# A hybrid decoder layer on eight cores: residual load over the projections' arrays, causal mask on VectorE, an unevenly cut end

## Chip, cores and metric

The kernel runs on the 8 cores of one Trainium2 chip. Core 2b + j works on batch element b; of its 32 query blocks of 128 tokens it owns the 16 with parity j, 2048 tokens. No core talks to another. The metric is the time of the slowest core in microseconds, median of the runs. In the text TensorE is PE in the rows, VectorE is DVE, ScalarE is ACT, GpSimd is POOL, SyncE is SP.

## The reference

```python
h = rmsnorm(x, norm_mix_g); q, k, v, lru_u, lru_g = split(h @ w_in)      # D_MODEL 1024, five parts of 512
attn = diff_attention(q, k, v)       # 4 heads, two softmax maps of width 64 per head, v of width 128, ALiBi,
                                     # s = where(dist >= 0, s - slope*dist, -inf); p = softmax0 - lam*softmax1
u = causal_depthwise_conv(lru_u)     # width 4
lru = rg_lru(u, gates) * gelu(lru_g) # a = exp(8 r log_sigmoid(L)), mult = sqrt(1 - a^2), linear scan over tokens
x = x + concat(attn, lru) @ w_out
x = x + square(relu(rmsnorm(x) @ w_up)) @ w_down                         # D_FF 4096
return rmsnorm(x, final_g)           # x: (4, 4096, 1024) float32
```

## The kernel before

**Layout.** Everything is held with features on the partitions. The sequence is cut into eight chunks c of 512 tokens. Per chunk TensorE projects 16 groups of eight matmuls: v (4), k (4), u (4), q (2), g (2). A group is two halves, "a" and "b", of four matmuls of 512 columns (eight of 256 for q and g), and fills one PSUM bank. DVE or ACT empties the bank (`kev`, `vev`, `qev`, `uev`, `gev`). Only three banks, F0 to F2, serve all such groups (NF = 3); the gates of the recurrence (`z`), the transposes of the heads (`tp`), the sums of squares (`st`, `mst`) and the broadcasts of a norm (`bc`, `mbc`) use the same three.

**Recurrence.** For each chunk and each of four channel groups: POOL's first tap (`tap`), three DVE steps of the convolution (`conv`), a copy to bf16 (`ucb`), two gate matmuls, two Tanh (`tz`), an Exp (`ae`), POOL's square `W`, DVE's `iu`. Then ACT does one Sqrt and one Gelu for the whole chunk (`sg`, each with its own table load), POOL multiplies (`bx`), DVE scans (`sc`) and POOL mixes into LM (`mx`).

**Attention.** A unit n is one step of 256 keys for two query blocks of one head: scores S(n) (four matmuls of 128 columns into one of three S banks), exp by ACT into PT[n % 6] (bf16, 128x512), values PV(n) (four matmuls into O). Head h of chunk pair p is item i = 4p + h; its last unit is the one on the diagonal (32 such units among 544). It gets its causal mask by a fifth matmul, identity times a table of 0 and -30000, into the S bank (line 783). After PV of the last unit DVE makes the difference of the two maps (`t1`, lines 1117 to 1123), which frees O, then `t2`, POOL's power `pt`, `ab`, a transpose and `te`.

**MLP.** Owned tokens are two halves f of 1024, each two tiles tt of 512. For each: W_out in eight groups (`wo`), whose sums with the residual (`woe`, line 1161) stay in X1[f]; POOL's product with the gain (`hm`); four rounds of W_up (`up`, DVE `upr`, ACT Square `upa`) and W_down (`dn`, `dne`); then the final norm: ACT squares blocks 0 to 3 and 4 to 7 (`sx`, line 915), `mst`, `mms`, POOL's power (`mpw`), `md4`, `mbc`, `mrb`, eight results `y` on DVE (line 1203), and two stores `yd` of four blocks each. Weight sets S = 0 to 17 stream into two buffers WS by DMA from POOL (`ws`, two parts each). X1[0] is the array X10, X1[1] lies over K. The first half of the residual is loaded by SP (`xr`, line 1441) when the recurrence is done.

**Order.** One Python planner (`Plan.run`) simulates all engines with a fixed duration and a priority for each item and writes the order of every engine; each engine then runs its list in order, with semaphores. Groups of `wo`, `up` and `dn` of f = 0 have the lowest priority and fill TensorE between attention steps. Where the planner sees TensorE idle for over 0.8 us it puts dummy matmuls (`fill`, `warm`) of 128 columns; in front of a half "a" these stand behind the wait for its bank.

**Memory.** Arrays of the projections (`sA`) and of the MLP (`sB`) share the same space, in the order of their lines. Before the change X10 lay over RI, W, UC and UB, which the recurrence uses to its end.

Of the kernel before, what the change touches and what calls it, by code (L numbers as in the profile page):

```python
# [198 lines left out]

NORMS = [(f, w, tt) for f in range(2) for w in range(2) for tt in range(2)]  # L200


def make_plan():
# [116 lines left out]
    for n, (p, h, u) in enumerate(UNITS):  # L320
        i = 4 * p + h
        P.add("PE", ("S", n), 0.44 if is_diag(n) else 0.226, 1, [("qp", i)] +
# [6 lines left out]
        P.add("PE", ("PV", n), 0.228, 0, [("ex", n), ("vone", 0)] + vs +  # L329
# [12 lines left out]

    for f in range(2):
        for tt in range(2):
            P.add("SP", ("xr", f, tt), 0.1, 0, lru_done if f == 0 else [("S", NU - 1), ("PV", NU - 1)])
# [28 lines left out]
        for w in range(2):  # L374
            for tt in range(2):
                q = norm_seq(f, w, tt)
                for hh in range(2):
                    src = [("woe", f, tt, 4 * hh + x) if w == 0 else ("dne", f, 3, tt, 4 * hh + x) for x in range(4)]
                    old = [("F", ("mst",) + NORMS[q - 1], "ab"[hh])] if q else lru_done
                    P.add("ACT", ("sx", f, w, tt, hh), 1.8, 1.1, src + old)  # L380
# [9 lines left out]
        for tt in range(2):  # L390
            for n in range(8):
                P.add("DVE", ("y", f, tt, n), 0.67, 0.6, [("mrb", f, 1, tt), ("sx", f, 1, tt, n // 4)])
            for hh in range(2):
                P.add("SP", ("yd", f, tt, hh), 0.1, 0, [("y", f, tt, 4 * hh + x) for x in range(4)])
                P.add("DQ", ("ydd", f, tt, hh), 5.0, 0, [("yd", f, tt, hh)])
# [32 lines left out]
def build_program(debug=False):  # L428
# [21 lines left out]
    with ExitStack() as es:  # L450
# [44 lines left out]
        with ExitStack() as sA:  # L495
            WIN = [sb(f"WIN{g}", [128, 8, 512], BF, sA) for g in range(5)]
            X = [sb(f"X{i}", [128, 8, 512], BF, sA) for i in range(2)]
            RI = sb("RI", [128, 8, 512], F32, sA)
# [4 lines left out]
            SQ = sb("SQ", [128, 4, 512], BF, sA)  # L503
            RB = [sb(f"RB{i}", [128, 512], F32, sA) for i in range(2)]
# [4 lines left out]
        with ExitStack() as sB:  # L509
            WS = [sb(f"WS{i}", [128, 8, 1024], BF, sB) for i in range(2)]  # L510
            R = [sb(f"R{i}", [128, 512], F32, sB) for i in range(NR)]
            D4M = sb("D4M", [128, 4, 128], F32, sB)
            HM0 = sb("HM0", [128, 2, 8, 512], BF, sB)
            X10 = sb("X10", [128, 2, 8, 512], F32, sB)
# [21 lines left out]
        ident, negm = idb[:, 0:128], idb[:, 128:256]  # L536
# [6 lines left out]
        def act_place(f, j, tt):  # L543
# [23 lines left out]
        s_wcp, s_xcp, s_pw, s_ucb, s_W, s_bx, s_mx, s_pt, s_hm, s_mpw, s_tap, s_cpool, s_ones = (sem(n) for n in (  # L567
            "s_wcp", "s_xcp", "s_pw", "s_ucb", "s_W", "s_bx", "s_mx", "s_pt", "s_hm", "s_mpw", "s_tap", "s_cpool", "s_ones"))
# [38 lines left out]
        def pe_program(e):  # L607
# [39 lines left out]
            def squares(B, src, half, c0):  # L647

                for s in range(4):
                    for c in range(4):  # L650
                        ins = e.matmul(B[:, s:s + 1], lhsT=src[:, c0 + c, s * 128:(s + 1) * 128],  # L651
                                       rhs=ones_bf[:, 0:1], start=(half == "a" and s == 0 and c == 0),
                                       stop=(half == "b" and s == 3 and c == 3))
# [19 lines left out]
            def filler(g, half):  # L673
# [6 lines left out]
                if kind == "st":  # L680
# [3 lines left out]
                    ins = squares(B, SQ, half, 0)  # L684
                    if half == "a":
                        ins.then_inc(s_sta, 1)
                elif kind == "mst":
                    f, v, tt = g[1:]
                    w.wait_ge(s_sx, count["sx", f, v, tt, 0 if half == "a" else 1])
                    ins = squares(B, SQX, half, 0 if half == "a" else 4)  # L690
# [73 lines left out]
            def scores(n):  # L764
# [20 lines left out]
                ins.then_inc(s_s, 1)  # L785

            def values(n):
# [3 lines left out]
                w.wait_ge(s_ex, n + 1)  # L791
                if n == first[i] and i > 0:
                    w.wait_ge(s_o, count["t1", i - 1])
# [26 lines left out]
        def act_program(e):  # L820
# [82 lines left out]
            def row_squares(f, v, tt, hh):  # L903
                for x in range(4):
                    dne_or_woe(w, f, 3 if v else -1, tt, 4 * hh + x)
# [5 lines left out]
                elif hh == 0:  # L911
# [3 lines left out]
                e.activation(out=SQX[:, 4 * hh:4 * hh + 4, :], in_=X1[f][:, tt, 4 * hh:4 * hh + 4, :],  # L915
# [50 lines left out]
        def dve_program(e):  # L966
# [109 lines left out]

            def first_row():
# [128 lines left out]
            for n, key in enumerate(order["DVE"]):  # L1206
# [23 lines left out]
                elif kind == "iu":  # L1230
                    gated(*a)
                elif kind == "fl":
# [29 lines left out]
        def pool_program(e):  # L1262
# [97 lines left out]
            def gained(f, tt, n):  # L1360
                w.wait_ge(s_woe, count["woe", f, tt, n])
                if f:
                    w.wait_ge(s_pv, NU)
                e.tensor_scalar(out=HM[f][:, tt, n, :], in0=X1[f][:, tt, n, :], scalar1=pcol(PC_GMLP + n), scalar2=1.0,
                                op0=ALU.mult, op1=ALU.mult).then_inc(s_hm, 1)

            def slices(Sx, part):
                w.wait_ge(s_f, f_upto(set_before(Sx)))
                e.dma_start(out=WS[Sx % 2][:, 4 * part:4 * part + 4, :],  # L1369
                            in_=wml[Sx % 9][:, 4 * part:4 * part + 4, :]).then_inc(d_ws[Sx % 2], 16)  # L1370

# [7 lines left out]
            for key in order["POOL"]:  # L1379
# [29 lines left out]
                elif kind == "mpw":  # L1409
                    row_root(*a)  # L1410


        def sp_program(e):
            w = Lane(e)
            for key in order["SP"]:
# [16 lines left out]
                elif kind == "xr":  # L1432
                    f, tt = a
                    if f == 0:
                        w.wait_ge(s_mx, total["POOL", "mx"])
                        w.wait_ge(s_car, total["DVE", "car"])
                        w.wait_ge(s_ucb, total["POOL", "ucb"])
# [4 lines left out]
                elif kind == "yd":  # L1442
                    f, tt, hh = a
                    w.wait_ge(s_y, upto([("y", f, tt, 4 * hh + x) for x in range(4)]))
# [124 lines left out]
```

## Time and profile before

| | |
|---|---|
| runs | 1128.66, 1129.1 and 1222.91 us, median 1129.1 |
| the profiled execution | 1126.27 us; span of the slowest core 1125.2 us (others 1118.2 to 1123.4) |
| TensorE busy | 1077.7 us, 96% of the span, 9178 matmuls |
| VectorE busy | 598.4 us, 53% |
| ScalarE busy | 622.7 us, 55% |
| GpSimd busy | 273.7 us, 24% |
| mean granted clock, slowest core | 0.987 |
| chain that ended last | PE 75%, DVE 10%, DMA 6%, issue 5%, ACT 2% |

The projections run up to about 491 us of the span, interleaved with attention, which ends at about 644 us; then the MLP runs alone. A matmul's record is longer than the time it keeps TensorE, so that neighbours overlap: TensorE's pace is read from starts and counts. A granted clock of 1.00 is 2.4 GHz, 0.50 is 1.2 GHz.

### The profile page before, as it was taken

What the parts mean: (1) busy time and instruction counts of PE and PEld (TensorE: products, weight loads), DVE (VectorE), ACT (ScalarE), POOL (GpSimd) and SP (SyncE); (2) the same over time, 40 slices, a digit from 0 to 9 for tenths busy, and PEclk for the clock granted to TensorE, in tenths of its full rate; (3) what the DMA queues carried; (4) which work ended last, traced back from release to release, by engine and by line L of the source; (5) the groups of instructions that cost most, each with busy time, mean ns of one, the idle gap of its engine ahead of it and who ended that gap; (6) DMA issues with size and microseconds to landing.
All of it is one profiled execution on the core that took longest, in us unless ns stands there. A gap on an engine that the chain in (4) does not pass through costs nothing.

```text
span 1125.2 us, 25573 instructions; the slowest of 8 cores (1118.2 to 1125.2 us)
## 1 busy us (share of the span) xinstructions
PE 1077.7 (96%) x9178; PEld 666.7 (59%) x9178; DVE 598.4 (53%) x1147; ACT 622.7 (55%) x924; POOL 273.7 (24%) x358
## 2 busy tenths in 40 slices
PE   9988989899999999998999999999999999999995
PEld 7555557577768576867777744444444544444443
DVE  3587868777767556664332343344347343333435
ACT  4558488898999889799889703030322311121221
POOL 2444354554444334234220000000005100000000
PEclk9999899999999999998999999999999999999998
DMA  9820020220110200444003084444448444444403
GB/s 279 266 39 2 8 32 6 35 39 2 15 25 3 39 2 1 77 77 150 3 10 69 11 216 75 75 75 75 75 75 225 75 76 76 75 75 75 75 1 150
DMA packets 11066, 77.69 MB, mean 69 GB/s; under 512 B 1216, under 2 KB 1216, under 8 KB 3008
## 3 DMA queue, kind: packets, MB, share of 16 engines
q0 software_dynamic: 7056, 44.31, 22.2%
q1 hardware_dynamic: 3744, 31.46, 8.1%
q8 instruction: 77, 1.26, 0.5%
q14 instruction: 45, 0.37, 0.1%
q10 hardware_dynamic: 144, 0.29, 0.1%
HBM read 111.97 MB, written 8.39 MB: 107 GB/s over the span
## 4 chain that ended last, share of the span: by engine, by line
PE 75%; DVE 10%; DMA 6%; issue 5%; ACT 2%; POOL 1%; DVEq 0%; SPq 0%; POOLq 0%; ACTq 0%
PE F L658 51%; PE O L801 9%; PE S L780 8%; DVE UC L1067 3%; PE F L725 2%; DMA V<-win 2%; DMA X<-xb 2%; DMA K<-win 2%; PE F L651 1%; DVE OC L1119 1%; PE F L731 1%; DVE UB L1057 1%; DVE JK L1133 1%; PE F L699 1%; DVE K L1203 1%
## 5 line engine op out<-in xcount | busy, mean ns | idle before, releaser
L900 ACT ACTIVATE PT<-S,CST 128x512 bf16<-128x512 f32 x512 | 325.5, 696 | 44.5 <-PE S L780 40.7
L801 PE MATMUL O<-V,PT 128*128 128x129 bf16 x2176 | 213.1, 222 | 8.3 <-ACT PT L900 5.5
L780 PE MATMUL S<-QP,K 128*128 128x128 bf16 x2176 | 210.9, 221 | 0.9 <-ACT PT L900 0.4
L801 PEld LDWEIGHTS O<-V,PT 128*128 128x128 bf16 x2176 | 153.4, 99 | 54.2 <-issue 20.4
L1171 DVE SCALAR_TENSOR_TENSOR R<-F,RBM 128x512 f32<-128x512 f32 x128 | 88.3, 691 | 148.3 <-PE F L658 148.0
L936 ACT ACTIVATE AM<-R 128x512 bf16<-128x512 f32 x64 | 40.2, 629 | 226.3 <-DVE R L1171 226.3
L780 PEld LDWEIGHTS S<-QP,K 128*128 128x128 bf16 x2176 | 147.1, 99 | 16.0 <-issue 5.7
L658 PE MATMUL F<-AM,WS 128*128 128x512 bf16 x640 | 154.1, 379 | 1.7 <-DVE X L1179 1.2
L658 PE MATMUL F<-LM,WS 128*128 128x512 bf16 x640 | 154.4, 379 | 0.0
L658 PE MATMUL F<-X,WIN 128*128 128x512 bf16 x512 | 130.9, 386 | 3.9 <-DVE K L1022 2.1
L658 PE MATMUL F<-HM,WS 128*128 128x512 bf16 x512 | 115.6, 379 | 0.0
L658 PE MATMUL F<-V,WS 128*128 128x512 bf16 x512 | 112.5, 379 | 0.0
L658 PEld LDWEIGHTS F<-AM,WS 128*128 128x128 bf16 x640 | 60.9, 98 | 73.7 <-issue 6.7
L658 PEld LDWEIGHTS F<-LM,WS 128*128 128x128 bf16 x640 | 61.8, 98 | 71.7 <-issue 1.1
L1369 POOL DMA_DIRECT2D WS<-wml x36 | 19.8, 551 | 342.1 <-PE F L658 342.0
L1067 DVE SCALAR_TENSOR_TENSOR UC<-UB,CST,UC 128x512 f32<-128x512 f32 x96 | 80.2, 835 | 17.1 <-POOL UC L1315 9.7
L658 PEld LDWEIGHTS F<-V,WS 128*128 128x128 bf16 x512 | 50.1, 98 | 60.5 <-issue 0.6
L658 PEld LDWEIGHTS F<-HM,WS 128*128 128x128 bf16 x512 | 49.0, 98 | 54.1
L936 ACT ACTIVATE LM<-R 128x512 bf16<-128x512 f32 x64 | 40.2, 629 | 69.6 <-DVE R L1171 69.6
L1179 DVE TENSOR_TENSOR X<-F,X 128x512 f32<-128x512 f32 x64 | 44.2, 691 | 60.6 <-PE F L658 56.5
L1179 DVE TENSOR_TENSOR K<-F,K 128x512 f32<-128x512 f32 x64 | 44.2, 691 | 60.0 <-PE F L658 57.1
L658 PEld LDWEIGHTS F<-X,WIN 128*128 128x128 bf16 x512 | 46.6, 99 | 46.3 <-issue 10.4
(124 smaller groups left out, 1259.0 us busy)
## 6 DMA issues: line engine op xcount, KB each, us to landing
WS<-wml POOLq DMA_DIRECT2D x36, 1024.0 KB, 14.0
X<-xb POOLq DMA_DIRECT2D x12, 512.0 KB, 8.0
K<-win SPq DMA_DIRECT2D x4, 1024.0 KB, 18.9
X<-xo SPq DMA_DIRECT2D x2, 2048.0 KB, 13.0
K<-xo SPq DMA_DIRECT2D x2, 2048.0 KB, 14.7
yT<-X SPq DMA_DIRECT2D x4, 1024.0 KB, 6.7
yT<-K SPq DMA_DIRECT2D x4, 1024.0 KB, 3.9
RI<-xb SPq DMA_DIRECT2D x2, 1024.0 KB, 9.9
```

Source lines behind the costliest of these rows:

```text
L651: ins = e.matmul(B[:, s:s + 1], lhsT=src[:, c0 + c, s * 128:(s + 1) * 128], rhs=ones_bf[:, 0:1], start=(half == "a" and s == 0 and c == 0) ...
L658: ins = e.matmul(B, lhsT=lhs(c), rhs=rhs(c), start=(c == 0), stop=(c == 7))
L699: ins = e.matmul(B[:], lhsT=ones_f[:], rhs=D4M[:].rearrange("p s t -> p (s t)"), start=True, stop=True)
L725: ins = e.matmul(B[:, y * 256:(y + 1) * 256], lhsT=WIN[wi][:, j, b0:b0 + 128], rhs=own(XC[:, j, :]), start=(j == 0), stop=(j == 7))
L780: ins = e.matmul(B[:, c0:c0 + 128], lhsT=kT, rhs=Qp[:, q0:q0 + 128], start=(x == 0 and m == 0), stop=(x == 1 and m == 1 and not is_diag(n)))
L801: ins = e.matmul(O[:, m, o0:o0 + 129], lhsT=Pt[:, p0:p0 + 128], rhs=V[:, kb, h, :], start=(u == 0 and x == 0), stop=(x == 1 and is_diag(n)))
L900: ins = e.activation(out=Pt[:], in_=B[:], func=AF.Exp, bias=BT[:, col:col + 1], scale=0.125)
L936: e.activation(out=act_place(f, n, tt), in_=R[q % NR][:], func=AF.Square).then_inc(s_upa, 1)
L1067: ins = e.scalar_tensor_tensor(out=o[:], in0=u[:, 1 + k:513 + k], scalar=pcol(PC_CW + cg * 4 + k), in1=o[:], op0=ALU.mult, op1=ALU.add)
L1171: e.scalar_tensor_tensor(out=R[q % NR][:], in0=F[bank["up", f, k, tt, n]][:], scalar=0.0, in1=RBM[tt][:], op0=ALU.max, op1=ALU.mult).then_ ...
L1179: e.tensor_tensor(out=X1[f][:, tt, n, :], in0=F[bank["dn", f, k, tt, n]][:], in1=X1[f][:, tt, n, :], op=ALU.add).then_inc(s_dne, 1)
L1369: e.dma_start(out=WS[Sx % 2][:, 4 * part:4 * part + 4, :], in_=wml[Sx % 9][:, 4 * part:4 * part + 4, :]).then_inc(d_ws[Sx % 2], 16)
```

## The change

It has three parts.

1. *Mask.* The fifth matmul of diagonal units is gone. The table in `consts` now holds 0 above the diagonal and 3.0e38 elsewhere, and DVE takes the minimum of PT and this table in place (`mk`, 128x512 bf16) after the exp; PV of that unit waits for it.
2. *Residual, first half.* SQ and RB move up in `sA`; X10 and HM0 move up in `sB`. X10[0] now lies over WIN4 and X0, X10[1] over X1, SQ and RB. SP loads the first tile when the groups of chunks 6 and 7 are projected, the second when chunk 7 is also read out of its banks. The gain products `hm` of f = 0 (HM0 now lies over RI) wait for the end of the recurrence on POOL.
3. *The end.* For the last norm (f = w = 1) the squares are cut into six and two blocks. In the last tile POOL makes results 1, 3 and 5 in two steps (`yg`: times the gain; `y`: times the norm), DVE the other five, and the store is four transfers of two blocks.

```diff
@@ planner
+            P.add("DVE", ("mk", n), 0.3, 0.1, [("ex", n)])
+        P.add("PE", ("PV", n), 0.228, 0, [("mk" if is_diag(n) else "ex", n), ("vone", 0)] + vs +
...
-            P.add("SP", ("xr", f, tt), 0.1, 0, lru_done if f == 0 else [("S", NU - 1), ("PV", NU - 1)])
+            P.add("SP", ("xr", f, tt), 0.1, 0, x10_free[tt] if f == 0 else [("S", NU - 1), ("PV", NU - 1)])
...
-                P.add("POOL", ("hm", f, tt, n), 0.85, 1, [("woe", f, tt, n)])
+                P.add("POOL", ("hm", f, tt, n), 0.85, 1, [("woe", f, tt, n)] + (lru_done if f == 0 else []))
@@ TensorE
-                                       start=(x == 0 and m == 0), stop=(x == 1 and m == 1 and not is_diag(n)))
-                if is_diag(n):
-                    ins = e.matmul(B[:], lhsT=ident, rhs=negm.unsqueeze(1).to_broadcast([128, 4, 128]), start=False,
-                                   stop=True)
+                                       start=(x == 0 and m == 0), stop=(x == 1 and m == 1))
...
+                if is_diag(n):
+                    w.wait_ge(s_mk, count["mk", n])
@@ DVE
+            def mask(n):
+                Pt = PT[n % NPT]
+                w.wait_ge(d_const, 16)
+                w.wait_ge(s_ex, n + 1)
+                P3 = Pt[:].rearrange("p (a t) -> p a t", a=4)
+                e.tensor_tensor(out=P3, in0=P3, in1=keep.unsqueeze(1).to_broadcast([128, 4, 128]),
+                                op=ALU.min).then_inc(s_mk, 1)
@@ POOL
+            def final_gain(f, tt, n):
+                w.wait_ge(s_sx, count["sx", f, 1, tt, sq_part(f, 1, n)])
+                w.wait_ge(s_dne, count["dne", f, 3, tt, n])
+                e.tensor_scalar(out=X1[f][:, tt, n, :], in0=X1[f][:, tt, n, :], scalar1=pcol(PC_GFIN + n), scalar2=1.0,
+                                op0=ALU.mult, op1=ALU.mult).then_inc(s_yg, 1)
+            def final(f, tt, n):
+                w.wait_ge(s_mrb, count["mrb", f, 1, tt])
+                w.wait_ge(s_yg, count["yg", f, tt, n])
+                e.tensor_tensor(out=X1[f][:, tt, n, :], in0=X1[f][:, tt, n, :], in1=RBM[tt][:],
+                                op=ALU.mult).then_inc(s_yp, 1)
@@ SP
-                        w.wait_ge(s_mx, total["POOL", "mx"])
-                        w.wait_ge(s_car, total["DVE", "car"])
-                        w.wait_ge(s_ucb, total["POOL", "ucb"])
+                        w.wait_ge(s_f, f_upto(groups_of(6) + groups_of(7) + [("st", 7)]))
+                        w.wait_ge(s_sq, total["ACT", "sq"])
...
+                    size = 8 // y_parts(f, tt)
+                    blocks = range(part * size, (part + 1) * size)
```

The planner is run again with these items, so nearly every row of every engine moves. Three places:

TensorE before the change, at the Sqrt and Gelu of chunk 7. The last row but three, on PT3, is the value step of the first unit whose exp comes behind Gelu; the rows on WS0 are halves of W_out groups.

```order
L658 MATMUL F1<-AM,WS0 128x512 x4
L801 MATMUL O<-V,PT1 128x129 x4
L780 MATMUL S1<-QP2,K 128x128 x4
L801 MATMUL O<-V,PT2 128x129 x4
L780 MATMUL S2<-QP2,K 128x128 x4
L658 MATMUL F1<-LM,WS0 128x512 x4
L801 MATMUL O<-V,PT3 128x129 x4
L780 MATMUL S0<-QP2,K 128x128 x4
L780 MATMUL S1<-QP2,K 128x128 x4
L801 MATMUL O<-V,PT4 128x129 x4
```

TensorE after the change, at the same place; here the first value step whose exp comes behind Gelu is the last row, on PT0. F2 and F1 hold W_out blocks 3 and 4, and held blocks 0 and 1 before.

```order
L693 MATMUL F0<-AM,WS0 128x512 x4
L835 MATMUL O<-V,PT4 128x129 x4
L693 MATMUL F0<-LM,WS0 128x512 x4
L835 MATMUL O<-V,PT5 128x129 x4
L699 MATMUL F2<-ones_bf 128x128 x22
L693 MATMUL F2<-AM,WS0 128x512 x4
L693 MATMUL F1<-AM,WS0 128x512 x4
L693 MATMUL F2<-LM,WS0 128x512 x4
L693 MATMUL F1<-LM,WS0 128x512 x4
L835 MATMUL O<-V,PT0 128x129 x4
```

Before, one half group stood right ahead of that value step and the next W_out group came 33 units later; now five halves and 22 dummy matmuls stand there.

DVE before the change, from the last scans of the recurrence (L1090) to the first sums with the residual (L1161).

```order
L1090 SCALAR_TENSOR_TENSOR RI<-RI,CAR 128x512 x4
L1095 COPY CAR<-RI 128x4
L1104 COPY QP2<-AM 64x256
L1105 COPY QP2<-AM 64x256
L1117 RECIPROCAL RL<-O 128x4
L1119 TENSOR_SCALAR OC0<-O,RL,nlam 128x128 x2
L1123 SCALAR_TENSOR_TENSOR OC0<-O,RL,OC0 128x128 x2
L1133 SCALAR_TENSOR_TENSOR JK,SS<-OC0 128x128 x2
L1138 TENSOR_SCALAR SMT<-SS 128x2
L1147 TENSOR_SCALAR AB0<-OC0,PWT 128x128 x2
L1161 TENSOR_TENSOR X10<-F2,X10 128x512
```

DVE after the change: the sums (L1205) from the first on, with the scans (L1134) behind five of them, and the next mask (L1118).

```order
L1205 TENSOR_TENSOR X10<-F2,X10 128x512
L1205 TENSOR_TENSOR X10<-F1,X10 128x512
L1205 TENSOR_TENSOR X10<-F0,X10 128x512
L1205 TENSOR_TENSOR X10<-F2,X10 128x512
L1205 TENSOR_TENSOR X10<-F1,X10 128x512
L1134 SCALAR_TENSOR_TENSOR RI<-RI,CAR 128x512 x3
L1205 TENSOR_TENSOR X10<-F0,X10 128x512
L1134 SCALAR_TENSOR_TENSOR RI<-RI,CAR 128x512
L1139 COPY CAR<-RI 128x4
L1205 TENSOR_TENSOR X10<-F2,X10 128x512
L1148 COPY QP1<-AM 64x256
L1149 COPY QP1<-AM 64x256
```

The sums with the residual moved ahead of the scans.

DVE after the change, its last rows: sums of W_down (L1223, into K where X1[1] lies), results (L1247), the means and the diagonal of the last norm.

```order
L1223 TENSOR_TENSOR K<-F0,K 128x512
L1247 SCALAR_TENSOR_TENSOR K<-K,CST,RBM0 128x512 x2
L1223 TENSOR_TENSOR K<-F2,K 128x512
L1247 SCALAR_TENSOR_TENSOR K<-K,CST,RBM0 128x512 x2
L1231 TENSOR_SCALAR SM2<-F1 128x4
L1239 TENSOR_TENSOR D4M<-idf,RS2 128x512
L1247 SCALAR_TENSOR_TENSOR K<-K,CST,RBM1 128x512 x5
```

POOL after the change, its last rows: powers of the last two norms (L1438), gain products (L1424) and results (L1430).

```order
L1438 TENSOR_TENSOR RS2<-SM2,mhalf 128x4
L1424 TENSOR_SCALAR K<-K,CST 128x512 x3
L1438 TENSOR_TENSOR RS2<-SM2,mhalf 128x4
L1430 TENSOR_TENSOR K<-K,RBM1 128x512 x3
```

Before, DVE had the last two W_down sums next to each other, three results of the first tile behind them and eight of the second at the end; POOL ended with the two powers alone.

## Rows read from the trace of the kernel before

**Rows 1.** TensorE's timeline: start us, length us, engine, line, operation, out<-in, count.

```profile
491.77 0.38 PE L783 MATMUL S<-CST 128*128 128x512 bf16 x1
491.99 0.39 PE L801 MATMUL O<-V,PT 128*128 128x129 bf16 x4
```

**Rows 2.** The chain that ended last: start us, length us, what.

```profile
649.33 176.12 PE F L658 x816
```

**Rows 3.** Windows view: stretch, us, busy (instructions) per engine, PEclk, DMA share, GB/s.

```profile
60.00:130.00 70.00, 61.95 (x551) 40.66 (x549) 56.55 (x135) 45.77 (x67) 30.57 (x40) 0.95 0.10 17
...
495.00:500.00 5.00, 4.84 (x50) 3.28 (x49) 3.96 (x13) 4.79 (x9) 2.85 (x4) 1.00 0.98 182
...
510.00:515.00 5.00, 4.81 (x46) 4.84 (x47) 5.00 (x3) 3.94 (x8) 4.96 (x3) 0.50 0.00 0
515.00:520.00 5.00, 4.92 (x72) 4.20 (x71) 2.39 (x3) 4.96 (x9) 2.35 (x1) 0.96 0.00 0
520.00:525.00 5.00, 4.26 (x61) 3.43 (x59) 2.65 (x12) 5.00 (x10) 0.00 (x0) 1.00 0.73 216
525.00:530.00 5.00, 5.00 (x80) 4.38 (x76) 0.48 (x2) 5.00 (x10) 0.69 (x1) 1.00 0.92 321
530.00:650.00 120.00, 119.77 (x1416) 88.27 (x1414) 39.09 (x105) 100.38 (x162) 17.82 (x25) 1.00 0.17 43
```

**Rows 4.** ScalarE's timeline at the last chunk's Sqrt and Gelu.

```profile
502.40 1.28 ACT L883 ACT_TABLE_LOAD   x1
...
508.07 1.28 ACT L900 ACT_TABLE_LOAD   x1
```

**Rows 5.** TensorE's timeline behind Gelu; in brackets idle time before, and its releaser.

```profile
510.19 0.59 PE L801 MATMUL O<-V,PT 128*128 128x129 bf16 x4 [5.48 <-ACT PT L900]
```

**Rows 6.** SP's timeline, the load of the residual's first half.

```profile
519.89 2.81 SPq L1441 DMA_DIRECT2D X<-xo  x2
```

**Rows 7.** DVE's timeline, the first sums with the residual.

```profile
530.14 1.89 DVE L1161 TENSOR_TENSOR X<-F,X 128x512 f32<-128x512 f32 x3 [3.73 <-DMA X<-xo]
```

**Rows 8.** Groups by line and form: busy us, mean ns, idle before, releasers.

```profile
L1341 POOL TENSOR_TENSOR RI<-RI,W 128x512 f32<-128x512 f32 x32 | 46.0, 1462 | 37.1 <-ACT GB L885 37.1
...
L1090 DVE TENSOR_TENSOR_SCAN RI<-RI,CAR 128x512 f32<-128x512 f32 x28 | 40.6, 1469 | 8.0 <-POOL RI L1341 7.8
...
L1315 POOL TENSOR_SCALAR UC<-UB,CST 128x512 f32<-128x512 f32 x32 | 26.3, 823 | 64.3 <-DVE UB L1057 29.0 <-DVE RI L1074 18.4 <-ACT GB L885 9.4
...
L783 PE MATMUL S<-CST 128*128 128x512 bf16 x32 | 12.2, 381 | 0.0
...
L1161 DVE TENSOR_TENSOR X<-F,X 128x512 f32<-128x512 f32 x16 | 10.9, 690 | 29.6 <-PE F L658 25.9 <-DMA X<-xo 3.7
...
L1105 DVE COPY QP<-AM 64x256 bf16<-64x256 bf16 x32 | 9.0, 281 | 0.4
```

**Rows 9.** TensorE's timeline at the end of a head.

```profile
521.22 0.82 PE L801 MATMUL O<-V,PT 128*128 128x129 bf16 x8
...
524.11 0.62 PE L801 MATMUL O<-V,PT 128*128 128x129 bf16 x8 [0.18 <-DVE OC L1123]
```

**Rows 10.** DMA view, 486 to 540 us: issues, KB each, us to landing.

```profile
WS<-wml POOLq DMA_DIRECT2D x2, 1024.0 KB, 12.3
```

**Rows 11.** The timeline of all engines at the end.

```profile
1108.77 1.91 ACT L915 ACTIVATE SQX<-K 128x2048 bf16<-128x2048 f32 x1 [6.25 <-DVE K L1179]
...
1111.84 1.01 POOL L1377 TENSOR_TENSOR RS<-SM,mhalf 128x4 f32<-128x4 f32 x1 [14.41 <-DVE SM L1187]
...
1115.82 5.39 DVE L1203 SCALAR_TENSOR_TENSOR K<-K,CST,RBM 128x512 f32<-128x512 f32 x8 [2.18 <-ACT RBM L927]
```

**Rows 12.** The stores' line L1445 (yT), all eight of them.

```profile
DMA to landing us min/median/max: 3.9/4.8/15.1
```

**Rows 13.** The timeline of POOL's products and DVE's scans of the last chunk.

```profile
508.19 6.77 POOL L1341 TENSOR_TENSOR RI<-RI,W 128x512 f32<-128x512 f32 x4 [6.20 <-ACT GB L885]
...
509.63 7.59 DVE L1090 TENSOR_TENSOR_SCAN RI<-RI,CAR 128x512 f32<-128x512 f32 x4 [7.84 <-POOL RI L1341]
```

More of the change, by code:

```diff
@@ L197, in norm_seq, with cut, sq_part, y_engine @@
     return (f * 2 + w) * 2 + tt
+def cut(f, w):
+    return 6 if (f, w) == (1, 1) else 4
+def sq_part(f, w, n):
+    return 0 if n < cut(f, w) else 1
+def y_engine(f, tt, n):
+    return "POOL" if (f, tt) == (1, 1) and n in (1, 3, 5) else "DVE"
+def y_parts(f, tt):
+    return 4 if (f, tt) == (1, 1) else 2
 NORMS = [(f, w, tt) for f in range(2) for w in range(2) for tt in range(2)]
@@ L377, in make_plan @@
                 for hh in range(2):
[L378 to L380 removed]
+                    blocks = [n for n in range(8) if sq_part(f, w, n) == hh]
+                    src = [("woe", f, tt, n) if w == 0 else ("dne", f, 3, tt, n) for n in blocks]
+                    same = q and cut(f, w) == cut(*NORMS[q - 1][:2])
+                    old = [("F", ("mst",) + NORMS[q - 1], "ab"[hh] if same else "b")] if q else lru_done
+                    P.add("ACT", ("sx", f, w, tt, hh), 0.1 + 0.43 * len(blocks), 1.1, src + old)
                 group(("mst", f, w, tt), 0.82, 2, [("sx", f, w, tt, 0)], [("sx", f, w, tt, 1)])
@@ L391, in make_plan @@
             for n in range(8):
[L392 to L395, printed above, removed]
+                free = [("sx", f, 1, tt, sq_part(f, 1, n))]
+                if y_engine(f, tt, n) == "POOL":
+                    P.add("POOL", ("yg", f, tt, n), 0.72, 0.6, free)
+                    P.add("POOL", ("y", f, tt, n), 1.08, 0.5 + 0.01 * n, [("mrb", f, 1, tt), ("yg", f, tt, n)])
+                else:
+                    P.add("DVE", ("y", f, tt, n), 0.67, 0.6, [("mrb", f, 1, tt)] + free)
+            parts = y_parts(f, tt)
+            for part in range(parts):
+                P.add("SP", ("yd", f, tt, part), 0.1, 0, [("y", f, tt, part * 8 // parts + x) for x in range(8 // parts)])
+                P.add("DQ", ("ydd", f, tt, part), 10.0 / parts, 0, [("yd", f, tt, part)])
     P.time = P.run()
@@ L645, in read_out, with squares @@
                     w.wait_ge(s_mrb, count[("mrb",) + t[1:]])
-            def squares(B, src, half, c0):
+            def squares(B, src, half, blocks):
                 for s in range(4):
-                    for c in range(4):
-                        ins = e.matmul(B[:, s:s + 1], lhsT=src[:, c0 + c, s * 128:(s + 1) * 128],
+                    for c in blocks:
+                        ins = e.matmul(B[:, s:s + 1], lhsT=src[:, c, s * 128:(s + 1) * 128],
                                        rhs=ones_bf[:, 0:1], start=(half == "a" and s == 0 and c == 0),
-                                       stop=(half == "b" and s == 3 and c == 3))
+                                       stop=(half == "b" and s == 3 and c == blocks[-1]))
                 return ins
@@ L683, in filler @@
                     w.wait_ge(s_sq, count["sq", c, 0 if half == "a" else 1])
-                    ins = squares(B, SQ, half, 0)
+                    ins = squares(B, SQ, half, range(4))
                     if half == "a":
@@ L1363, in gained @@
                     w.wait_ge(s_pv, NU)
+                else:
+                    w.wait_ge(s_mx, total["POOL", "mx"])
+                    w.wait_ge(s_car, total["DVE", "car"])
                 e.tensor_scalar(out=HM[f][:, tt, n, :], in0=X1[f][:, tt, n, :], scalar1=pcol(PC_GMLP + n), scalar2=1.0,
@@ L1468, in _const_tables @@
     qq = np.arange(128)[None, :]
[L1469 removed]
+    tri = np.where(kk > qq, 0.0, 3.0e38).astype(np.float32)
     cbf = np.concatenate([ident, tri], axis=1).astype(bf)
```

58 lines of the change are left out of this document (38 added, 20 removed).

## The prediction

> **What bounds the kernel now.** I read the windows view first: the granted clock and the count of TensorE instructions in each stretch, since a busy share near 100% hides slack here (neighbouring matmuls overlap in the records). One score or value step is four matmuls, 0.22 to 0.23 us from start to start, and the mask matmul takes the same 0.22 us slot [rows 1]; a 512-column matmul costs 176.12 / 816 = 0.216 us, a half group of four 0.86 us [rows 2]. So one matmul of a step is 0.056 us. In the end of attention (530 to 650 us) TensorE is never idle at full clock [rows 3]: it sets the pace there, and in the dense MLP after it. Two places are worse. In 60 to 130 us it is idle for 8 of 70 us, the clock is 0.95, and DVE is busy for 56.6 us [rows 3]. And at the last chunk's Sqrt and Gelu, ScalarE is away from 502.40 until its exps resume behind the table load at 508.07 + 1.28 = 509.35, 6.95 us [rows 4], and TensorE stands still for 5.48 us [rows 5]. The granted clock is 0.50 (1.2 GHz) in the next 5 us, and 46 matmuls are begun where 72 and 80 are in later stretches [rows 3].
>
> What this place loses, from the counts [rows 3]: idle 5.48; in 510 to 515 us 46 x 0.056 = 2.6 us of full-clock work in 4.8 us, 2.2 lost; in 515 to 530 us (72 + 61 + 80) x 0.056 = 11.9 us of work in 15, 3.1 lost, with ScalarE busy 5.00 of 5 in two of the three. Sum 10.8 us. The reason is in the DMA and DVE rows: the residual's first half is issued at 519.89, after the recurrence, and the first W_out result waits for it until 530.14 [rows 6, 7]. Until then there is next to no other matmul work to put between the attention steps.
>
> **The change, part by part.** (1) *Mask.* 32 mask matmuls leave TensorE [rows 8], 32 x 0.22 = 7.0 us of slots. Twelve of them belong to the first chunks, which run before about 200 us, where slack and DVE, not TensorE, pace the kernel; I count those as nothing and the other 20 as 20 x 0.22 = -4.4 us (bounds 0 and -7.0). DVE gets 32 operations of 128x512 bf16, an operation that this trace does not show. Bounds: above 0.69 us (the same shape with float32 from PSUM), below 0.28 (a copy of 64x256 bf16) [rows 8]. I take 0.4, since the operands are bf16 in SBUF as in the copy: 12.8 us in all, of which 12 x 0.4 = 4.8 fall where DVE is busy for 81% of the time [rows 3]. About a fifth of that, +1.0 us, I let show. The Trainium skill ("VectorE: DVE Perf Modes", The perf-mode tier table, and the fixed 151 cycles of The TRN2 errata) gives bf16 tensor_tensor two elements per cycle, an estimate of 0.42 us; by it the sum would stay. The mask also puts itself between exp and value matmul in the last unit of every head, whose result the output chain waits for. At a head's end that chain takes from the last value step begun at 521.22 to the next at 524.11, of which TensorE counted only 0.18 as a wait for DVE [rows 9]. The mask adds about 0.4 + two handoffs of 0.15 = 0.7 us; six PT buffers and other matmuls cover it, so 0 here. Uncovered it would be 32 x 0.7 = 22 us (rival C).
>
> (2) *The residual's first half.* X10 now lies over WIN4, X0, X1, SQ and RB, free once chunk 7 is projected, so the load is issued behind the last g group instead of after the recurrence. The order of TensorE shows what is gained: behind the last unit before Gelu there was no group left, now five half groups stand there, the last four in a row, 5 x 0.86 = 4.3 us. But the third of those half groups beyond the three banks, block 3, needs a bank that only the sum with the residual frees. From the last g group to it TensorE has 18 steps, six halves, two gates and one transpose: 18 x 0.225 + 6 x 0.86 + 0.43 + 0.11 = 9.8 us. The transfer, alone on the queues, took 530.14 - 519.89 = 10.25 us [rows 6, 7]. It now shares them with the second weight set: in the old run those two loads took 12.3 us to land, with a DMA share of 0.98 in 495 to 500 us [rows 3, 10]. In the new order 11 steps, four g halves and two gates stand between their release and the residual's, 11 x 0.225 + 4 x 0.86 + 0.43 = 6.3 us, so the residual shares for the other 6 us and loses 3: it lands at 13 us, the first sum frees the bank at 14. Bounds: 10.25 + 0.9 = 11.2 and, waiting for all of the weights, 17. So TensorE waits 14 - 9.8 = 4.2 us here (1.4 to 7), then runs 22 dummy matmuls of 128 columns that the planner set there (22 x 0.056 = 1.2 us, pure cost behind the wait), then 3.5 us of real work, after which the exps are back. Half-clock time I put at 0 to 2.2, taken 1. New loss 4.2 + 1.2 + 1.0 = 6.4 instead of 10.8: **-4.4 us** (-8 to 0). What TensorE does in the hole is W_out work that is missing later, so the gain stays. POOL's gain products of f = 0 now wait for the recurrence; they did so before through the residual, and the up groups come late enough.
>
> (3) *The end.* Old chain: the last squares 1108.77 + 1.91, power at 1111.84, results from 1115.82 for 5.39 us, then a 1024 KB store that lands after 3.9 us at best [rows 11, 12]. The squares of blocks 6 and 7 alone, two blocks instead of four, lie between half of 1.91 and all of it; nearer to half, 1.05: -0.9. Against it, the first part has six blocks (1.5 x 1.91 = 2.9 us) and starts only after block 5, so that ScalarE is free about as late as block 7 is summed, and DVE now has two results of the first half in front of that sum: +0.4. POOL must do three gain products (0.82 each [rows 8]) before the power: they start after the long squares and hold the power back 0 to 1.0 us, taken +0.5. Results: five on DVE (5 x 0.67 = 3.4) beside three on POOL (1.46 each = 4.4 [rows 8]). They do not run side by side freely: POOL's four products and DVE's four scans, both reading two arrays in SBUF, took 6.77 and 7.59 us in one stretch of 9.03 [rows 13], where their means over all of the kernel (1.46 and 1.47 [rows 8]) add up to 11.7: an overlap that leaves 77%. The eight results take 3.4 + 4.4 = 7.8 us one behind the other, 6.0 at 77%, instead of 5.4: +0.6. The last store has 512 KB: between 3.9 (nothing gained) and 1.95 (half), taken 2.5, -1.4. Sum -0.9 + 0.4 + 0.5 + 0.6 - 1.4 = **-0.8 us** (-3 to +2). Were the two to exclude each other wholly, the split would cost 7.8 - 5.4 = 2.4 us in place of 0.6 and the time would be 1122.3; I give that a third of the forecast's chance, since 77% lies nearer to exclusion than to free overlap (50%). The Trainium skill ("SBUF — State Buffer", Who interferes with whom) states just this rule, that a DVE instruction with two SBUF inputs and a GpSimd one that reads SBUF block each other; by it this part of the change speaks against itself.
>
> Sum: -4.4 + 1.0 - 4.4 - 0.8 = -8.6 us. The whole order is laid anew, with ten more dummy matmuls (0.6 us, of which 1.2 are counted above), so the early stretch may move by some us either way; no row gives it a sign. The span is 1125.2 in a profiled execution of 1126.3; 1126.3 - 8.6 = 1117.7. The runs' median is 1129.1, 2.8 above that execution: 1129.1 - 8.6 = **1120.5**.
>
> **Rivals.** A, *the residual lands too late to help* (20%): the transfer waits for all of the weights (17 us), TensorE stands 7 us in front of block 3, the clock falls as it did, and the loss is 7 + 1.2 + 2.2 = 10.4, as before. Left are the masks and the end: 1129.1 - 4.4 + 1.0 - 0.4 - 0.8 = 1124.5. For it: 0.98 DMA share [rows 3]. Against: two queues share.
> B, *everything counts* (17%): all 32 slots (-7.0), the hole filled up to the dummies (10.8 - 2.6 = -8.2), the end at its bound (-3): 1111. For it: TensorE sets the pace after 530 us. Against: the overlap of 77% [rows 13] and the early stretch.
> C, *slower: the mask's wait* (15%): DVE works in order, so a mask that waits for a late exp holds back bank evictions behind it, of which TensorE has three banks in flight; and each head's output chain is 0.7 us longer. It decides from 8.6 / 32 = 0.27 us uncovered per mask. At 0.5 uncovered: +16 - 8.6 makes 1136.5. For it: DVE busy 56.6 of 70 us early, and 524.11 already waits for DVE with no other work in between [rows 3, 9]. Against: that wait was 0.18 us.
> The forecast itself has 48%.
>
> **Numbers.** The range 1109 to 1132 takes in forecast, A, most of B and C's mild half, about 0.8. About 2%, 22.6 us, is what a measurement of this kernel can tell from no change. Faster than 1106.5 needs more than B: 4%. Slower than 1151.7 needs C uncovered in full (22 - 8.6 = +13.4 gives 1142.5) and an upset order on top: 4%. Within: 92%.
>
> **What would show it.** Mask operations near 0.4 us on DVE. No mask matmul. At the last Gelu, TensorE idle in front of the W_out group of block 3, with the first sum waiting for the residual's load, about 4 us, where 5.48 stood in front of the value step; more than 6 is A, under 1 is B. Waits of value steps for DVE's mask above 8 us in total would be C. At the end, DVE's and POOL's results stretching over 6 to 7 us, and the last store about 2.5. Wrong would be above all an early stretch that moves by more than 5 us, on which this sum is silent.

## The result and the profile after

| | before | after |
|---|---|---|
| median of five runs each, side by side | 1130.65 us | 1114.15 us |
| ratio, 95% interval | | 0.9864 [0.9852, 0.9876] |
| the profiled execution, span of its slowest core | 1126.27, 1125.2 us | 1115.07, 1113.5 us |
| spans of the eight cores | 1118.2 to 1125.2 us | 1102.3 to 1113.5 us |

The gain is 1.36 +- 0.12%, 15.4 us of the median before, where 8.6 were forecast: under 2%, and the time lies inside the range. Two of the five runs before (1222.91 and 1283.15 us) fell in a slower state, into which executions of most kernels here fall at times, so ratios and intervals here use the other, fast runs alone, while the times are medians of all. The sum behind the forecast is another matter: three terms were forecast, and most of the gain came from a fourth place, which it had left at 0. That the total came near is luck.

The page of the changed kernel, busy time of each engine and the chain that ended last by engine:

```profile
PE 1066.3 (96%) x9156; PEld 661.3 (59%) x9156; DVE 610.5 (55%) x1176; ACT 623.5 (56%) x924; POOL 275.7 (25%) x364
...
PE 85%; DVE 5%; DMA 3%; issue 3%; ACT 2%; POOL 1%; DVEq 0%; ACTq 0%; POOLq 0%; SPq 0%
```

TensorE's waits in the changed kernel (core 3): what is waited for, us in total, times, longest.

```profile
PE F L699 <- DVE X L1205: 8.0, 1, 8.0
PE O L835 <- DVE PT L1118: 5.7, 3, 4.2
PE F L772 <- DVE AB L1191: 2.9, 3, 2.3
PE F L686 <- ACT SQ L881: 2.6, 3, 1.6
```

and the same view of the kernel before (core 7):

```profile
PE F L651 <- ACT SQ L847: 5.5, 5, 2.4
PE F L737 <- DVE AB L1147: 5.5, 6, 2.0
PE O L801 <- ACT PT L900: 5.5, 1, 5.5
PE F L731 <- POOL UCB L1330: 3.0, 3, 2.0
```

Two new waits, for the residual's sum (8.0) and for the mask (5.7), stand against one old wait of 5.5 and smaller ones for the norms' squares and the heads' output.

**The early stretch.** ScalarE's timeline at chunk 7's Sqrt and Gelu, which stood at 502.40 and 508.07 [rows 4]:

```profile
478.99 1.28 ACT L917 ACT_TABLE_LOAD   x1
...
484.66 1.28 ACT L934 ACT_TABLE_LOAD   x1
```

Both stand 23.4 us earlier, and the last group of g 19.3 us (490.8 on core 7 before, 471.5 on core 3 after). Part of that is work put off (343 attention units instead of 364 stand in front of the last group of g), part is time won. The windows view, 200 to 300 us, core 0, of before:

```profile
200.00:300.00 100.00, 92.95 (x1076) 70.56 (x1087) 77.47 (x148) 88.94 (x133) 48.63 (x54) 1.00 0.07 12
```

and after:

```profile
200.00:300.00 100.00, 97.39 (x1127) 74.84 (x1141) 79.11 (x158) 90.52 (x141) 49.96 (x60) 1.00 0.08 14
```

In the same 100 us TensorE begins 51 matmuls more on this core, 31 to 76 on the eight. To read all stages alike I take from each stage's length what its matmuls need at full pace (counts by the starts in the trace; 0.216 us for 512 columns, 0.109 for 256, 0.056 for 128, 0.455 for the float32 broadcasts, 0.034 for the sums of squares). What is left is slack (dummies count as work), here in us, as the mean of the six cores whose records are complete:

| kernel | 0 to 200 us | 200 us to last group of g | from there to first W_up | rest | length from the start of the last W_down matmul | span |
|---|---|---|---|---|---|---|
| before | 26.9 | 17.1 | 12.9 | 2.6 | 17.7 | 1121.8 |
| after | 28.0 | 10.9 | 10.2 | 2.0 | 17.9 | 1107.6 |
| after's order, mask on TensorE | 23.7 | 6.6 | 10.0 | 1.5 | 17.9 | 1105.4 |
| before, one price changed | 17.4 | 10.7 | 13.0 | 2.3 | 17.7 | 1104.4 |
| changed, residual split | 28.8 | 10.6 | 3.4 | 1.2 | 18.6 | 1101.8 |

Mask slots apart, 1.1 us are lost up to 200 us, 6.2 are won from there to the last group of g, 2.7 behind it, none at the end.

**The mask.** Its group by form, and DVE's timeline where its longest wait stands:

```profile
L1118 DVE TENSOR_TENSOR PT<-PT,CST 128x512 bf16<-128x512 bf16 x32 | 15.4, 485 | 14.1 <-ACT PT L934 13.9
```

```profile
100.60 1.24 DVE L1148 COPY QP<-AM 64x256 bf16<-64x256 bf16 x1
101.86 1.21 DVE L1149 COPY QP<-AM 64x256 bf16<-64x256 bf16 x1
103.10 1.39 DVE L1118 TENSOR_TENSOR PT<-PT,CST 128x512 bf16<-128x512 bf16 x1
```

GpSimd's and TensorE's timelines there:

```profile
100.50 3.70 POOL L1387 TENSOR_TENSOR RI<-RI,W 128x512 f32<-128x512 f32 x3
```

```profile
104.63 0.59 PE L835 MATMUL O<-V,PT 128*128 128x129 bf16 x4 [4.19 <-DVE PT L1118]
```

A mask mostly takes 0.40 to 0.43 us (27 of 32). At 103.10 it takes 1.39, and the two copies ahead of it 1.24 and 1.21, though copies of this form had a mean of 0.28 [rows 8]. All three lie beside GpSimd's products of 100.50 to 104.20. That is no single case: on the eight cores the 298 such copies with GpSimd idle took 0.20 to 0.23 us each, and the 32 beside these products 0.43 to 1.25, mean 1.02. TensorE stands still meanwhile for 4.19 us.

**The residual.** SP's issue, DVE's first sum, and TensorE behind it:

```profile
471.86 2.23 SPq L1509 DMA_DIRECT2D X<-xo  x2
```

```profile
489.38 1.89 DVE L1205 TENSOR_TENSOR X<-F,X 128x512 f32<-128x512 f32 x3 [9.62 <-DMA X<-xo]
```

```profile
490.22 2.50 PE L699 MATMUL F<-ones_bf 128*128 128x128 bf16 x22 [7.96 <-DVE X L1205]
```

The DMA view of 455 to 500 us (KB each, us to landing), and the windows there:

```profile
X<-xo SPq DMA_DIRECT2D x2, 2048.0 KB, 18.9
WS<-wml POOLq DMA_DIRECT2D x2, 1024.0 KB, 15.9
```

```profile
480.00:485.00 5.00, 2.25 (x16) 1.13 (x15) 0.00 (x0) 4.95 (x5) 0.21 (x1) 1.00 1.00 223
485.00:490.00 5.00, 0.00 (x0) 0.00 (x0) 0.62 (x2) 2.79 (x4) 4.71 (x4) 0.52 0.97 364
490.00:495.00 5.00, 4.78 (x28) 3.21 (x29) 1.27 (x3) 0.00 (x0) 0.00 (x0) 0.50 0.54 229
```

The hole is where it was forecast, longer than forecast on this core: 7.96 us. On the eight cores it is 4.34 to 8.75, mean 6.4. The weights, issued at 465.62 (6.2 us ahead of the residual; 6.3 were forecast), land after 10.0 and 21.9 us instead of 12.3 [rows 10], the second, issued at 466.26, at 488.1. The residual's first tile is there at 489.3. So the loads share the transfer engines almost to the end of both, not for 6 us (before and after, the residual's second tile of 2 MB is asked for right behind the first as well); the windows from 470 to 490 have shares of 0.97 to 1.05. The granted clock falls to 0.52 and 0.50, as it did at the old hole [rows 3]: TensorE had stood still since 482.26. The 22 dummies run at half speed and take 2.3 us up to the start of the next matmul, and the 16 matmuls of the four half groups behind them 4.9 us, where 16 x 0.216 = 3.5 would do.

**The end**, all engines:

```profile
1094.77 3.71 ACT L950 ACTIVATE SQX<-K 128x3072 bf16<-128x3072 f32 x2 [4.94 <-DVE K L1223]
...
1097.77 2.59 POOL L1424 TENSOR_SCALAR K<-K,CST 128x512 f32<-128x512 f32 x3 [11.45 <-ACT SQX L950]
...
1099.08 0.16 DVE L1231 TENSOR_SCALAR SM<-F 128x4 f32<-128x4 f32 x1 [0.61 <-PE F L686]
1100.33 1.01 POOL L1438 TENSOR_TENSOR RS<-SM,mhalf 128x4 f32<-128x4 f32 x1
...
1104.28 4.60 POOL L1430 TENSOR_TENSOR K<-K,RBM 128x512 f32<-128x512 f32 x3 [2.94 <-ACT RBM L962]
1104.32 6.43 DVE L1247 SCALAR_TENSOR_TENSOR K<-K,CST,RBM 128x512 f32<-128x512 f32 x5 [2.18 <-ACT RBM L962]
```

The last squares take 1.05 us (mean of that form). The sum of squares is there at 1099.24, but the power begins only at 1100.33, when the third gain product is done. Eight results by two engines take 6.43 us, where DVE alone took 5.39 [rows 11]. Singly, DVE's three results beside GpSimd take 1.75 to 1.77 us each and the two behind it 0.74; GpSimd's take 1.26, 1.70 and 1.70.

### The profile page after: what moved, and what is told of

Its sections match the earlier page's. It is cut to its first block, busy times and chain, and to the rows that moved or that the text cites. A ratio compares the mean times of both kernels' runs of the same rounds, so it can differ in the third digit from the quotient of the medians.

```text
span 1113.5 us, 25652 instructions; the slowest of 8 cores (1102.3 to 1113.5 us)
## 1 busy us (share of the span) xinstructions
PE 1066.3 (96%) x9156; PEld 661.3 (59%) x9156; DVE 610.5 (55%) x1176; ACT 623.5 (56%) x924; POOL 275.7 (25%) x364
## 3 DMA queue, kind: packets, MB, share of 16 engines
q8 instruction: 77, 1.26, 0.5%
## 4 chain that ended last, share of the span: by engine, by line
PE 85%; DVE 5%; DMA 3%; issue 3%; ACT 2%; POOL 1%; DVEq 0%; ACTq 0%; POOLq 0%; SPq 0%
PE F L693 55%; PE O L835 10%; PE S L815 10%; PE F L760 4%; DMA X<-xb 2%; DMA X<-xo 2%; PE S L842 1%; PE F L686 1%; PE F L766 1%; PE F L699 1%; DVE UC L1102 1%; PE F L730 1%; PE F L734 1%; DVE AB L1191 1%; DVE K L1247 1%
## 5 line engine op out<-in xcount | busy, mean ns | idle before, releaser
L1223 DVE TENSOR_TENSOR X<-F,X 128x512 f32<-128x512 f32 x64 | 44.1, 691 | 72.2 <-PE F L693 68.0
L1223 DVE TENSOR_TENSOR K<-F,K 128x512 f32<-128x512 f32 x64 | 44.0, 691 | 59.1 <-PE F L693 55.6
```

Source lines behind the costliest of these rows:

```text
L1223: e.tensor_tensor(out=X1[f][:, tt, n, :], in0=F[bank["dn", f, k, tt, n]][:], in1=X1[f][:, tt, n, :], op=ALU.add).then_inc(s_dne, 1)
```

## The experiments

In each diff "-" is the kernel named. "Before" ran beside each; a ratio is always to it.

**1. Each part alone, and the mask back.** The first three are the kernel before with one part of the change, planned anew.

> The kernel before with the mask on DVE alone (residual and end as before), planned anew. By the prediction the mask is worth 3.4 us (4.4 of slots after 200 us, minus 1.0): 1127. By the rival that every slot counts, 7 us: 1123.5. By the rival that the new order of the projections' stretch is what brought most of the gain, 11 to 12 us: about 1119.

Measured: 1113.03 us, ratio 0.9872 [0.9849, 0.9894]. Nearly the whole gain.

> The kernel before with the earlier load of the residual's first half alone. By the prediction 4.4 us: 1126. The trace of the changed kernel shows 4.3 to 8.8 us of idle time in front of W_out block 3 instead of 5.5 in front of the value step, and no half clock behind it; by that, 2.7 us: 1128. If the transfer came too late to help (rival A), within 0.5 us of before.

Measured: 1124.1 us, 0.9969 [0.9957, 0.9981], -3.5 us; the hole is 6.2 us there on the slowest core. In the account of slack its stretch from the last group of g to the first W_up has 4.2 us less than before, and the two stretches ahead of it move by under 1 us: this gain lies where the part acts.

> The kernel before with the new end alone. By the prediction 0.8 us less. By full exclusion of DVE and POOL, as in the changed kernel's trace (results 6.4 us instead of 5.4, last store 2.6 instead of 3.9), 0.1 us more: no difference.

Measured: 1127.32 us, 0.9991 [0.9974, 1.0007]. Nothing clear of noise; -3 to +1 us.

The fourth keeps the order of every engine of the changed kernel, row by row, and does the mask on TensorE again (the table holds 0 and -30000 again, too):

```diff
-                                       start=(x == 0 and m == 0), stop=(x == 1 and m == 1))
+                                       start=(x == 0 and m == 0), stop=(x == 1 and m == 1 and not is_diag(n)))
+                if is_diag(n):
+                    ins = e.matmul(B[:], lhsT=ident, rhs=keep.unsqueeze(1).to_broadcast([128, 4, 128]), start=False,
+                                   stop=True)
...
-                if is_diag(n):
-                    w.wait_ge(s_mk, count["mk", n])
-                    mask(*a)
```

> The changed kernel with the order of every engine kept row by row, but the mask done by the fifth matmul again and no mask on DVE. If the masks' slots are what counts, 7 us more than the changed kernel: 1121. If they count only after 200 us, 4.4 more: 1118.5. If the new order itself brought the gain and the slots are hidden, less than 2 more: 1116. If the longer score step also delays exps in a chain, 9 or more.

Measured: 1111.65 us, 0.9854 [0.9828, 0.9879], the changed kernel's 0.9864 within the interval. 7.0 us of slots are back on TensorE, and 9.3 us of slack are gone (the four slack columns of the two rows add up to 51.1 and 41.8): the mask on DVE, as an operation, brings nothing that shows. By the two intervals it lies between 2 us won and 4 lost, and the 3.4 us that were forecast are outside. What brought the gain of "mask only" is then, for the greater part, the order that the planner lays once the mask is costed otherwise.

**2. The planner's number alone.** The kernel before, mask on TensorE, with one price changed in the planner:

```diff
-        P.add("PE", ("S", n), 0.44 if is_diag(n) else 0.226, 1, [("qp", i)] +
+        P.add("PE", ("S", n), 0.226, 1, [("qp", i)] +
```

> The kernel before; only the planner's price of a diagonal score step is 0.226 instead of 0.44, so that the same instructions run in another order (mask still a fifth matmul). If the change's gain comes from this one price, 13 us less than before: about 1115. If it comes from both new prices together or from chance, anything between 1115 and before.

Measured: 1111.52 us beside 1127.89, 0.9857 [0.9816, 0.9897], the gain of the whole change. No instruction of the calculation is added, removed or made shorter; the new plan has 24 dummy matmuls fewer (9154 matmuls, not 9178), 1.3 us at 0.056 each. Its table row shows where: 9.5 us less slack up to 200 us, 6.4 less up to the last group of g. The changed kernel has the second of these and nothing of the first, so the two orders are not alike, and that their totals agree is partly chance.

The counterpart keeps 0.44 and gives the plan a DVE item `mk` of 0.3 us that nobody executes:

> The kernel before; the planner alone counts with a mask of 0.3 us on DVE between exp and value step, which no engine executes (mask still a fifth matmul). If room for a DVE operation in the plan is what made the order good, 13 us less: about 1115. If not, within 5 us of before.

Measured: 1120.52 us, 0.9938 [0.9914, 0.9962].

Is 0.226 the truer price? A diagonal step with its mask takes 0.22 + 0.22 us [rows 1], so 0.44 was true and 0.226 is not. To see what any small new order does, a third price was moved that has nothing to do with it:

```diff
-            P.add("POOL", ("tap", c, cg), 0.72, 0.3, [("uev", c, cg)] + [("iu",) + t for t in two] +
+            P.add("POOL", ("tap", c, cg), 0.77, 0.3, [("uev", c, cg)] + [("iu",) + t for t in two] +
```

> The kernel before; only the planner's price of POOL's first tap is 0.77 instead of 0.72, which has nothing to do with the change and lays 1484 of TensorE's 2064 items anew. If orders of this kind differ by chance, it may move by 5 us or more either way; if the new order is good for a reason of its own, this one stays within 3 us of before.

Measured: 1131.53 us, 1.0045 [1.0024, 1.0066]. So three orders of the same work lie at -1.4%, -0.6% and +0.45% (the last two with 32 dummies fewer and 10 more, 1.8 and 0.6 us). Three are few, but enough to show that the order alone moves the time by more than any part of the edit, and here the true price was not the one that gave the better order.

**3. The mask's own cost.** The changed kernel in its order; each mask on DVE is done twice.

```diff
+                step(e.tensor_tensor(out=P3, in0=P3, in1=keep.unsqueeze(1).to_broadcast([128, 4, 128]), op=ALU.min))
```

> The changed kernel, same order on every engine; behind each of the 32 masks on DVE the same operation stands once more (the result is the same), and the value product waits for the second. It measures what the mask on DVE costs where it stands. 32 x 0.42 us = 13.4 us more of DVE's work. If DVE's idle time hides it all, the time stays at about 1114. If each mask stands on the path that the value product waits for, 32 x 0.42 = +13 us (1127). My theory, from the same-order run with the mask back on TensorE (its slots cost 7.0 us more, and waits and the rest took 9 us less): a part of the masks is on the path; +3 to +8 us, 1117 to 1122, with TensorE's waits for the mask of DVE rising from 5.7 us to 9 or more.

Measured: 1132.57 us, 1.0043 [1.0029, 1.0058], 18 to 20 us above the changed kernel (by medians and by ratios) and 10 above what I expected. Its waits:

```profile
PE O L835 <- DVE PT L1119: 17.2, 24, 4.7
```

TensorE now waits 24 times for a mask, not 3, and 11.5 us longer in all. The second masks took more than the 0.42 us that I counted, too: their group has a mean of 0.58, 18.6 us in all. DVE's idle time, 45% of the changed kernel's span, hides none of it. The value steps stand in the order with little between them and their mask, and DVE is in order: rival C's mechanism is there, and the first copy had just enough cover (3 waits).

**4. The end.** The changed kernel, all eight last results on DVE; cut and four stores stay.

```diff
-    return "POOL" if (f, tt) == (1, 1) and n in (1, 3, 5) else "DVE"
+    return "DVE"
```

> The changed kernel with all eight last results on DVE, still squares of six and two blocks and four stores. If DVE and POOL exclude each other (results 6.4 us, gain products 0.9 us in front of the power), the time from the last W_down group to the end falls from 17.9 to 16.0 us. If POOL's share had helped, it grows.

Measured: 1109.78 us, 0.9842 [0.9817, 0.9866]; the intervals of the two ratios touch, but the trace is plain. The end, from the start of the last W_down matmul, is 16.0 us long on the mean of the six cores instead of 17.9:

```profile
1096.70 1.01 POOL L1438 TENSOR_TENSOR RS<-SM,mhalf 128x4 f32<-128x4 f32 x1 [13.11 <-DVE SM L1231]
...
1100.68 5.39 DVE L1247 SCALAR_TENSOR_TENSOR K<-K,CST,RBM 128x512 f32<-128x512 f32 x8 [2.18 <-ACT RBM L962]
```

From the start of the last squares (1092.03 here, 1094.77 there) to the power it takes 4.67 us instead of 5.56, 0.9 less, and the results take 1.04 less. GpSimd's help cost 1.9 us; cut and smaller stores alone gain 1.7 (17.7 to 16.0).

**5. The hole.** The changed kernel, with the residual's first tile in two transfers: blocks 4 to 7 lie over X0, free once chunk 6 is projected, and are asked for then; blocks 0 to 3 come as before. W_out blocks 4 to 7 go first.

```diff
+    P.add("SP", ("xe", 0), 0.1, 0, [fin(g) for g in groups_of(6)] + [("sq", 6, 1)])
+    P.add("DQ", ("xed", 0), 5.0, 32.5, [("xe", 0)])
...
+                elif kind == "xe":
+                    w.wait_ge(s_f, f_upto(groups_of(6)))
+                    w.wait_ge(s_sq, count["sq", 6, 1])
+                    e.dma_start(out=X10[:, 0, 4:8], in_=xo[0, 0][:, 4:8]).then_inc(d_xe, 16)
```

> The changed kernel, with the residual's first tile in two transfers of 1 MB: blocks 4 to 7 land over the array that comes free with chunk 6, and are asked for then, blocks 0 to 3 after chunk 7 as before; W_out's blocks 4 to 7 are computed first. Planned anew. If the hole of 4 to 9 us ahead of the dummies is the landing of the 2 MB transfer issued after chunk 7 (my theory), it goes or falls under 2 us, and the stretch from the last group of the projections to the first W_up group has 4 to 6 us less beside its matmuls: about 1108 to 1110. The rival: the transfer engines are full there (shares near 1.0 at 470 to 490 us), so an earlier part only shifts the others (the MLP's weights land later, and the hole moves): 1112 to 1116. The new order of the list can move the early stretch by some us either way, which is read apart (0 to 400 us).

Measured: 1107.13 us, 0.9818 [0.9801, 0.9835]. TensorE's longest waits there (its DVE mask is L1123):

```profile
PE O L840 <- DVE PT L1123: 7.8, 4, 4.2
PE F L698 <- DVE AM L1077: 2.5, 1, 2.5
PE F L777 <- DVE AB L1196: 2.4, 3, 1.7
```

The wait for the residual's sum is gone, and the stretch from the last group of g to the first W_up has 3.4 us of slack instead of 10.2. The stretches before it keep theirs (39.4 and 38.9), so here the gain (0.46% by the ratios, 5 us; 7 by the medians) is no draw of the order. The hole was the landing of one 2 MB transfer. That it shares full engines did not matter once its first half had been asked for early: that half landed after 4.9 us, long before its use, and the other, 1 MB, still took 15.2 us to land (core 1) without a wait for it on TensorE.

**6. Together.** Mask on TensorE, price 0.226, residual over the projections' arrays, the end as in 4; and the same with the split of 5.

> A candidate that beats both: the mask stays the fifth matmul on TensorE, the planner's price of the diagonal score step is the short one (0.226), the residual's first half lands over the projections' arrays as in the change, the last results are all on DVE with the cut at 6 of 8 columns and four stores. If the parts add: 1127.9 - 16.4 (price alone) - 3.5 (residual alone) - 3.2 + 1.5 (the end with the results on DVE, against the end alone) = about 1106. If the gains overlap, since both the price and the residual change when units of attention are taken ahead of the last group: 1110 to 1112.

> The candidate before, with the residual's first tile split in two transfers as in the split run. If the split takes the hole of 4 to 9 us away, 4 to 5 us below the candidate: 1101 to 1103. If the full transfer engines only shift it, the same as the candidate within 2 us.

Measured: 1103.9 us, 0.9787 [0.9770, 0.9804], and 1100.11 us, 0.9757 [0.9738, 0.9776], each beside 1128.48. Both beat both kernels; the second is 2.4% under the one before and, 0.9757 / 0.9864, 1.1% under the changed one, without any mask on DVE. The first is 2 us better than the sum said. The split gains 3.4 us, a little less than its 4 to 5: the candidate had 6.3 us of slack in that stretch and keeps 3.3.

## Why the prediction came out as it did

**The mask (-4.4 + 1.0).** The pieces were right: 32 slots of 0.22 us went, and the DVE operation takes 0.40 to 0.43 us undisturbed, as estimated. The step that failed is that slots saved count where TensorE sets the pace and DVE's part shows only by a fifth of 4.8 us. In one and the same order the mask on DVE costs as much as it saves (0.9864 against 0.9854, 7.0 us of slots against 9.3 of slack), and a second copy costs 18 us or more. The mask stands between an exp and a value step that nothing else separates, and in its worst place, beside GpSimd, it takes three times as long. The bounds (0 to -7.0) held; the net term should have been 0.

**"The early stretch may move by some us either way; no row gives it a sign."** That was true of its sign and wrong of its weight, and it is what the prediction itself named as the way to be wrong: an early stretch that moves by more than 5 us. The order alone is worth about -12 us: 0.9854 for the changed order with the mask on TensorE, less 0.0031 for the residual and 0.0009 for the end, leaves 1.06%. (That counts the parts as adding, each measured with its own order, and so is an estimate.) The price change alone, with nothing else, gives -16 us. This term, left at 0 in the sum, is larger than all the others together. Why just these orders run with less slack I can't show: the cause inside the order stays open. What is shown is that a changed price alone moves the time, one by -1.4%, another by +0.45%.

**The residual (-4.4).** Place, sign and dummies as forecast. Mis-sized was the landing: 17.5 us after the issue on core 3 and not 13, since the loads share until both are done, not for 6 us. On the eight cores it took 13.8 to 18.2, where before it had been 7.6 to 10.3. The wait is 8.0 us (mean of the cores 6.4) instead of 4.2, the dummies cost 2.3 instead of 1.2, and the half clock takes 1.4 from the half groups behind them instead of 1.0: 11.7 us on this core where 6.4 were forecast, no less than the 10.8 before. By the marker that the prediction set (over 6 us) this is rival A's hole, on half of the cores. Yet rival A's price was wrong with it: it left the part 0.4 us, and the part gains 3.5 alone (in the right stretch), and 2.7 of slack in the changed kernel. Four cores waited under 6 us, and the W_out work done ahead of the hole stays done; how much each of these accounts for is not shown.

**The end (-0.8).** Squares -0.9 (1.05 us measured), their later start (+0.4 forecast; from the last W_down matmul's start to theirs 1.76 us instead of 1.27) and the store (2.6 at best, 2.5 forecast) were right. The gain products hold the power back 1.1 us, twice the 0.5 taken. The results take 6.43 us, 1.04 more and not 0.6: between the 77% taken and full exclusion (7.8). The end is 0.2 us longer instead of 0.8 shorter. Mis-sized was the overlap. The 77% sets the stretch of 9.03 us against means, 1.46 and 1.47, that themselves hold products and scans stretched by each other; the same two groups by minimum, median and maximum (ns) in the kernel before:

```profile
L1341 POOL TENSOR_TENSOR RI<-RI,W x32: 1259/1271/2192, 102.6 to 512.8; 128x512 f32<-128x512 f32 x32
L1090 DVE TENSOR_TENSOR_SCAN RI<-RI,CAR x28: 1250/1280/2318, 164.8 to 516.0; 128x512 f32<-128x512 f32 x28
```

Four of each at their medians are 10.2 us, and 9.03 is 89% of that. With 1.26 us for a GpSimd product, 5 x 0.67 + 3 x 1.26 = 7.1 us, 6.3 at 89%: the row that was used had the measured 6.43 in it. The Trainium skill ("SBUF — State Buffer", Who interferes with whom) has the two block each other; the trace agrees in that DVE's results beside GpSimd's took 1.75 us or more where they took 0.67 alone.

**Rivals.** B (1111) is nearest in time, for another reason: neither all slots nor the end counted. C's waits were 5.7 us, under its mark of 8, but the doubled mask shows that its mechanism begins right there. The sum of the three named terms, as measured apart (mask 0, residual -3.5, end about -1), is -4.5 us, half of the forecast's -8.6. That the forecast still landed only 6.4 us above the result is luck: the order, unpriced, came down on the good side.

## What to carry over

Where a planner lays the order, a change of its items or prices is two changes. Run the old instructions in the new plan and the new instructions in the old order before crediting the edit, and try a few meaningless price changes to see how wide the spread is; here three price changes spanned 1.9%, more than any part of the edit was worth. Before taking an overlap from a mean, look whether the mean holds overlapped cases itself: minimum and median are beside it in the view. An operation that moves from a busy engine to a half idle one is not free if it enters the path between two others: double it in place and see. A transfer that many wait for is best split so that what is needed first is asked for first.

## What was not expected of the hardware

- DVE's short bf16 operations, not only its long float32 ones, stretch three to four times and more beside GpSimd's float32 products: a copy 1.24 us where the mean was 0.28, a mask 1.39 instead of 0.42.
- A 2 MB load beside two weight loads of 1 MB takes 17.5 us from its issue to its first reader, 10.25 without them [rows 6, 7] (a second load of 2 MB stood behind it both times), and one of the weight loads 21.9 instead of 12.3.
